# Old state of a chunked recurrent mixer: added by VectorE instead of through TensorE, and one wait moved

### What is the reference?

```python
def wkv7_scan(r, w, k, v, kk, a, s0, reverse):
    def step(s, inp):
        r_t, w_t, k_t, v_t, kk_t, a_t = inp
        s_kk = jnp.einsum('bhvk,bhk->bhv', s, kk_t)
        s = (s * w_t[:, :, None, :] - s_kk[..., None] * (kk_t * a_t)[:, :, None, :]
             + v_t[..., :, None] * k_t[..., None, :])
        return s, jnp.einsum('bhvk,bhk->bhv', s, r_t)
    xs = tuple(jnp.moveaxis(t, 1, 0) for t in (r, w, k, v, kk, a))
    s_fin, ys = lax.scan(step, s0, xs, reverse=reverse)
    return jnp.moveaxis(ys, 0, 1), s_fin
...
    for d in range(2):          # forward and backward over the tokens
        ...
        y, s_fin = wkv7_scan(rh, heads(w, RW_HEADS), heads(k_d, RW_HEADS), vh, kk,
                             heads(a, RW_HEADS), s_init, reverse=(d == 1))
```

### What was edited?

The product of the identity with the old state goes. After the copy of the outputs, VectorE adds the PSUM bank to `state_in` in place, and the two scalings read that sum from SBUF instead of the bank. The wait of TensorE for the state of the lane's chunk before moves from part 1 of the preparation (two transpositions into bank 0) to part 5 (transpositions into banks 2 and 3).

```diff
                 def prepare(part, d, n):
                     z = m.z[:, tile_of(n, d), :]
                     if part == 1:
-                        if n > 0:
-                            eng.wait_ge(*vec[d]("state_kept", n - 1))
                         eng.transpose(bank(d, 0)[0:64, 0:P], z[:, ZWD + 64 * d:ZWD + 64 * d + 64], ident)
...
                     elif part == 5:
                         eng.wait_ge(*vec[d]("factors", n))
+                        if n > 0:
+                            eng.wait_ge(*vec[d]("state_kept", n - 1))
                         for q in range(2):
...
                         qs = slice(q * P, (q + 1) * P)
-                        eng.matmul(bank(d, 3)[:, qs], ident, m.state_in[d][:, q, :], start=(q == 0), stop=False, skip_group_check=True)
-                        eng.matmul(bank(d, 3)[:, qs], m.kd[d][:, qs], v[:, qs], start=False, stop=False, skip_group_check=True)
+                        eng.matmul(bank(d, 3)[:, qs], m.kd[d][:, qs], v[:, qs], start=(q == 0), stop=False, skip_group_check=True)
...
                     eng.tensor_copy(m.o[:, tile_of(n, d), d * GW:(d + 1) * GW], bank(d, 2)[:, 0:GW]).then_inc(vec[d].sem, vec[d].one("y_kept", n))
+                    o(eng.tensor_tensor(m.state_in[d][:, :, :], m.state_in[d][:, :, :], bank(d, 3)[:, 0:GW].rearrange("p (q x) -> p q x", q=2), ALU.add))
                     for q in range(2):
-                        ins = eng.scalar_tensor_tensor(m.state[d][:, q, :], bank(d, 3)[:, q * P:(q + 1) * P],
+                        ins = eng.scalar_tensor_tensor(m.state[d][:, q, :], m.state_in[d][:, q, :],
                                                        m.ends[d][:, 2 * q + 1:2 * q + 2], const(m, "blocks"), ALU.mult, ALU.mult)
```

### Where does the old version spend its time?

One profiled execution on the slowest core, in us unless ns is written; L12 is line 12 of the kernel. 1 busy time (PEld: TensorE's weight loads), 2 busy tenths in 40 slices (PEclk: granted clock), 3 DMA queues, 4 the chain that ended last, 5 costly groups with the idle time before them and its releaser, 6 DMA issues. The chain is left out here.

```text
span 4569.9 us, 54669 instructions
## 1 busy us (share of the span) xinstructions
PE 4126.5 (90%) x19746; PEld 2593.1 (57%) x19746; DVE 3241.8 (71%) x6875; ACT 895.7 (20%) x2281; POOL 1903.0 (42%) x1822
## 2 busy tenths in 40 slices
PE   8989789989869999999979897989988799999998
PEld 3357656544456666666644774755444566666665
DVE  6946565999877886666630566669998769766666
ACT  2112342222440000000010224411234300000000
POOL 0002231766725555544510122236665255544445
PEclk9989979999989999999989897899999899999999
DMA  8710012998989999999941000169999899999998
GB/s 314 241 43 3 21 38 95 370 394 340 366 288 385 408 408 408 406 408 407 404 158 43 7 2 21 38 220 397 385 337 334 310 403 408 408 408 406 406 408 352
DMA packets 390595, 1279.28 MB, mean 280 GB/s; under 512 B 39724, under 2 KB 79780, under 8 KB 387510
## 3 DMA queue, kind: packets, MB, share of 16 engines
q0 software_dynamic: 221184, 805.40, 45.4%
q1 hardware_dynamic: 169144, 470.38, 27.3%
HBM read 1234.03 MB, written 38.99 MB: 279 GB/s over the span
## 5 line engine op out<-in xcount | busy, mean ns | idle before, releaser
L1928 POOL DMA_INDIRECT z<-in_peer_v,experts x768 | 848.4, 1105 | 662.6 <-DVE w L2374 417.5
L1928 POOL DMA_INDIRECT z<-in_peer_u,experts x768 | 807.4, 1051 | 736.7 <-DVE state L2353 502.4
L2272 PE MATMUL ps<-hT,z 128*128 128x256 f32 x4096 | 925.8, 379 | 1.5 <-DMA z<-in_peer_ut 0.9
L2272 PEld LDWEIGHTS ps<-hT,z 128*128 128x128 f32 x4096 | 777.9, 190 | 214.6 <-issue 119.9
L2374 DVE SCALAR_TENSOR_TENSOR w<-z,state,w 128x1024 f32<-128x1024 f32 x508 | 651.4, 1282 | 270.6 <-DMA z<-in_peer_v,experts 264.1
L2353 DVE CUSTOM_DVE_ANT_0 z<-z,o 128x1024 f32<-128x1024 f32 x512 | 623.2, 1223 | 274.6 <-DMA z<-in_peer_u,experts 272.2
L2282 PE MATMUL ps<-w 128*128 128x512 f32 x1360 | 615.6, 595 | 27.5 <-DVE w L2407 17.8
L2293 PE MATMUL ps<-z,o 128*128 128x512 f32 x1024 | 463.5, 603 | 32.7 <-ACT o L2077 19.2
L2062 ACT ACTIVATE w<-ps 128x256 f32<-128x256 f32 x256 | 98.1, 383 | 1683.9 <-PE ps L2272 1683.8
L2282 PEld LDWEIGHTS ps<-w 128*128 128x128 f32 x1360 | 254.3, 190 | 296.2 <-issue 254.8
L2282 PE MATMUL ps<-z,w 128*128 128x512 f32 x688 | 330.2, 625 | 78.1 <-DVE w L2407 70.8
(11 more groups left out here) (463 smaller groups left out, 5236.6 us busy)
## 6 DMA issues: line engine op xcount, KB each, us to landing
z<-in_peer_ut SPq DMA_DIRECT2D x256, 512.0 KB, 10.6
w<-in_peer_v SPq DMA_DIRECT2D x170, 512.0 KB, 9.8
z<-in_peer_v SPq DMA_DIRECT2D x86, 512.0 KB, 9.8
gate<-in_w_mod SPq DMA_DIRECT2D x80, 512.0 KB, 4.6
w<-in_w_in SPq DMA_DIRECT2D x10, 2048.0 KB, 10.6
dense_gates<-z SPq DMA_DIRECT2D x8, 2048.0 KB, 9.4
dense_gates<-w SPq DMA_DIRECT2D x8, 2048.0 KB, 10.1
w<-dense_gates SPq DMA_DIRECT2D x16, 1024.0 KB, 18.7
```

The source lines that it names most:

```text
L1928: eng.indirect_dma_start(slot, None, at_layer_rows(table), bass.IndirectOffsetOnAxis(ap=m.experts[:, i % 2, k:k + 1], axis=0)).then_inc(lo ...
L2272: mm = eng.matmul(to[:, 0:NT], m.table_u[b % TABLE_U][:, c, :], m.hT[:, c, D0:TOK], start=(c == 0), stop=(c == KC - 1))
```

### What were the times without the change?

| what | value |
| --- | --- |
| median of three runs | 4570.8 us (4567.14 to 4576.2) |
| profiled execution | 4571.7 us, span 4569.9 us |
| PE busy over the span | 4126.5 us (90%) |
| DVE busy over the span | 3241.8 us (71%) |
| recurrent stage of layer 0, 330 to 450 us: PE, DVE, ACT, POOL busy | 111.36, 82.65, 31.79, 25.71 us |
| part of the stage of layer 1, 2720 to 2740 us: PE, DVE busy | 18.80, 14.31 us |

### What was expected?

The prediction took VectorE's unbroken stretch in every turn, not TensorE, to set the pace. An added 0.35 to 0.46 us in 18 turns gave 6.3 to 8.3 us, about +7.5 us: 4578.5 us, range 4571 to 4584.

### Did it help?

Change in run time: +0.52%.

The changed kernel took 4591.83 us (median of five runs, 4588.83 to 4601.99) against 4569.19 us before (five runs, 4567.14 to 4576.2): 22.6 us more, a ratio of 1.0052, 95% interval 1.004 to 1.0063. The profiled span grew by 17.1 us, from 4569.9 to 4587.0 us (this run took 4588.95 us, the others up to 4601.99 us).

What follows compares the result with a forecast made beforehand.

Steps and rivals of the forecast that it cites:

- VectorE sets the pace in the stretch from its first mask to the first level's addition; TensorE does not.: In each recurrent turn, VectorE shows no idle time from 372.12 to 379.55 us; TensorE's second level waits for its addition.
- The addition costs 0.35 to 0.46 us in each turn.: One 128x256 addition out of PSUM on VectorE's path, in 18 turns followed by a preparation: 6.3 to 8.3 us.
- The small allowance for shorter scalings out of SBUF: The two end-of-turn scalings on VectorE, 0.73 us together, may get up to 0.1 us shorter reading from SBUF.
- Taking the identity products off TensorE gains nothing, since the products behind them wait for VectorE's mask.: Two products per turn, about 0.45 us, leave TensorE; the turn's end stays, as L718 waits for the mask at 374.51 us.
- Letting the first transpositions go ahead gains nothing, since the reader of the first level sits behind VectorE's own queue.: Waits of about 0.75 us per turn go; level one starts some 0.5 us sooner, but L996 waits behind VectorE's queue.
- only idles longer there: Ahead of L718's products, TensorE's saved 0.45 us per turn just becomes idle time and does not reach the turn's end.
- The way to a clearly slower kernel that it named: Scalings do not shorten and all 20 turns pay addition and own wait in full, 0.5 us each: 4581 us.
- In a layer's last turn the saved products and the addition about cancel.: In the last turn of each layer, saved TensorE products and VectorE's added addition were claimed to about cancel.

### Why was the prediction wrong?

**Main cause.** The change made the kernel 22.6 us slower through one thing, the addition it puts on VectorE, in two ways. It lengthens VectorE's unbroken stretch at the end of each turn by 0.46 us, 7.4 us in the 16 regular turns (the eight of each layer in which a next chunk is prepared). And TensorE, which waits for the end of that stretch, idles for 1.41 us ahead of the second level where it had idled for 0.42 us; behind that gap its granted clock dropped to the lower level (0.50) for some 6.8 us in some of the turns, each of which took 2.65 us longer: four of the 16 regular turns in the profiled run, and a shorter fall in a fifth, 11.7 us together. With two products that nobody reads put into the gap the kernel took 4579.08 us, 12.8 us less than the changed kernel; in its profiled run the clock held at 1.00 there and every regular turn took 24.23 to 24.25 us. With the two other parts of the change taken back, one at a time, the clock still fell: 4587.23 us with the wait in its old place, 4588.61 us with the identity products back on TensorE. The addition alone, without both of them, was not run.

- *VectorE sets the pace in the stretch from its first mask to the first level's addition; TensorE does not.* Right. The stretch grew from 7.43 to 7.88 us, and TensorE's second level still started right behind that addition.
- *The addition costs 0.35 to 0.46 us in each turn.* Right, at its upper end: turns whose clock held grew from 23.78 to 24.24 us. The forecast counted 18 such turns; there are 16, so the sum of 6.3 to 8.3 us came out at 7.4 us with one error against the other. The small allowance for shorter scalings out of SBUF was for nothing: the two took 0.73 us out of PSUM and 0.74 us out of SBUF.
- *Taking the identity products off TensorE gains nothing, since the products behind them wait for VectorE's mask.* Right: the weight loads of those products waited 0.71 us for the mask instead of 0.26. With the products put back where nobody reads them the kernel took 4588.61 us, and no clear difference from the kernel without them shows (intervals of the ratio 1.0022 to 1.005 and 1.004 to 1.0063).
- *Letting the first transpositions go ahead gains nothing, since the reader of the first level sits behind VectorE's own queue.* Right: with only the wait moved the kernel took 4568.77 us, a ratio of 0.9993 (0.9984 to 1.0003).
- *TensorE "only idles longer there", that is, longer idle time on TensorE costs nothing.* This is the step that failed. The prediction said it of the idle time ahead of the products that wait for the mask, and it put the idle time ahead of the second level at nothing without working it out, though its own steps lengthen it: the transpositions come sooner and the addition that ends the wait comes later. In the kernel before, with idle pieces of 0.69 us (ahead of the transpositions) and 0.42 us, the clock had held in every regular turn; with 1.41 us at once it fell in five of 16. The idle time ahead of the products behind the mask was not needed for that: with the identity products put back it was 0.26 us as before, and the clock fell in five of 16 turns as well. The sum of +7.5 us thus lacked a term of about 12 us: 11.7 us by the turns of the profiled run, 12.8 us by filling the gap. The way to a clearly slower kernel that it named, 0.5 us in each turn and 4581 us, lacked the same term, and the measured time lies 8 us over the upper bound of 4584 us.
- *In a layer's last turn the saved products and the addition about cancel.* That interval went from 19.12 to 18.88 us in layer 0, and from 19.13 to 19.74 us in layer 1, where the clock fell some 2 us before the last copy (granted clock 0.73 from 2790 to 2798 us). Either way it is under 1 us in the changed kernel.

My own explanation after the result was in part wrong too: I took the moved wait for a share of the cause, since it joins two idle times into one. With the wait left in its old place the kernel took 4587.23 us, and in its profiled run (4599.05 us, the slowest of seven) the clock fell in seven of 16 regular turns. In that run TensorE idled 1.14 us and then 0.42 us, with its transpositions and one level's products between. And with the wait alone moved the kernel took 4568.77 us, though the clock fell once there too, for some 3.4 us, behind a gap of 0.95 us.

The Trainium skill, page "TensorE: Matmul & The Clock Gate", section "A second HAM failure mode: psum-queue depth-cycling", tells of a kernel in which frequent short idle times between groups of products make the clock swing between its two levels, the cost being paid between bursts. This case's trace agrees in that a short idle time came ahead of the fall: granted clock 1.00, a gap of 1.41 us, then 0.50, and 2.65 us lost.

Not settled: what decides in which turns the clock falls. With the same gap in each turn it fell in five of 16 regular turns of the changed kernel. The falls of 6.8 us began 0.1 to 0.4 us behind the end of the gap, the shorter ones about 2 us behind it. With the wait left in place, where the profiled run had seven falls, the seven runs spread from 4576.84 to 4599.05 us, wider than the 4575.01 to 4583.49 us with the gap filled; how often the clock fell in the runs without a profile is not known.

### What carries over to other kernels?

Before moving work off a nearly full TensorE to the engine that TensorE waits for, read not only that engine's added time but how TensorE's idle time in each turn grows, and look at the granted clock by stretches of a few us: here 0.46 us on VectorE cost 0.46 us a turn plus 2.65 us in some turns. Where regular turns come in two lengths after a change (24.24 and 26.89 us here), look at the granted clock of both before looking for a wait. Products that nobody reads, put into the gap, gave 12.8 us back, but leaving the old state's addition on TensorE, where it was hidden, stayed the faster kernel (4569.19 against 4579.08 us).

### What did the runs show of the hardware that was not expected?

- TensorE's clock fell to 0.50 in a stage where it is busy for about 90% of the time (125.57 of 140 us from 320 to 460 us), after a gap of 1.41 us, or after 1.14 and 0.42 us close together. With 0.95 us at once and nothing added on VectorE, it fell in one of 16 regular turns, for some 3.4 us, and that turn was 1.07 us longer.
- A fall lasted some 6.8 us and made its turn 2.65 us longer, or some 3.4 us and made it 1.07 to 1.14 us longer.
- The scaling of 128x128 with a mask took 346 ns (median) out of PSUM and 352 ns out of SBUF, so copying or adding into SBUF first brought this instruction nothing.
